# Values of a pair of heads move from the end of an even slot to the middle of the next odd one

## The edit

On PE, `values` leaves the end of even slots 2 to 16 and is called in the middle of odd slots 3 to 17, behind the two turns. The wait of `turn_b` for the copied values of the pair before goes from even heads to odd heads. On ACT, in odd slots from 3 on, the order copy of the values, copies of the turned probabilities, exponentials becomes exponentials, copy of the values, copies of the turned probabilities; in even slots and in slot 1 it stays. The three blocks become functions with the same instructions.

```diff
@@ ScalarE
-                if h >= 3 and h % 2 == 1 and h <= HEADS + 1:
-                    pair = (h - 3) // 2
-                    if pair == 0:
-                        sc.wait_ge(scanned, 2)
-                    sc.wait_ge(o_done, pair + 1)
-                    if pair >= 1:
-                        sc.wait_ge(o_ready, pair)
-                    sc.activation(o_raw, o_bank, ACT.Copy).then_inc(o_copied, 1)
-                if 1 <= h <= HEADS:
...
-                if 0 <= h < HEADS:
+                def exponentials():
...
+                def turned_out():
+
+                    m = MISC["att"] + 4 * (h - 1)
+                    sc.wait_ge(ta_done, h)
+                    if h >= 3 and h % 2 == 1:
+                        sc.wait_ge(o_done, (h - 1) // 2)
+                    sc.activation(pTa[(h - 1) % 2], misc(m + 2)[:, :], ACT.Copy).then_inc(misc_free[(m + 2) % 4], 1)
+                    sc.wait_ge(tb_done, h)
+                    sc.activation(pTb[(h - 1) % 2], misc(m + 3)[:, 0:256], ACT.Copy).then_inc(misc_free[(m + 3) % 4], 1)
+
+                def values_out():
+
+                    pair = (h - 3) // 2
+                    if pair == 0:
+                        sc.wait_ge(scanned, 2)
+                    sc.wait_ge(o_done, pair + 1)
+                    if pair >= 1:
+                        sc.wait_ge(o_ready, pair)
+                    sc.activation(o_raw, o_bank, ACT.Copy).then_inc(o_copied, 1)
+
+                odd = h >= 3 and h % 2 == 1
+                if 1 <= h <= HEADS and not odd:
+                    turned_out()
+                if 0 <= h < HEADS:
+                    exponentials()
+                if odd and h <= HEADS + 1:
+                    values_out()
+                if odd and h <= HEADS:
+                    turned_out()
@@ TensorE, turn_b
-                if h >= 2 and h % 2 == 0:
-                    pe.wait_ge(o_copied, h // 2)
+                if h >= 3 and h % 2 == 1:
+                    pe.wait_ge(o_copied, (h - 1) // 2)
@@ TensorE, slot i
-                    turn_a(h - 1)
-                    turn_b(h - 1)
-
-                mid = turns if 1 <= h <= HEADS else None
+                    if h <= HEADS:
+                        turn_a(h - 1)
+                        turn_b(h - 1)
+                    if h >= 3 and h % 2 == 1:
+                        values((h - 3) // 2)
+
+                mid = turns if 1 <= h <= HEADS + 1 else None
...
-                if 2 <= h <= HEADS and h % 2 == 0:
-                    values(h // 2 - 1)
```

## The computation

```python
p_c = masked_softmax(s_c, mask_c)
o_c = jnp.einsum('bqgjc,bcgd->bqgjd', p_c.astype(vc.dtype), vc)
...
p_s = masked_softmax(s_s, mask_s[:, :, :, None, :])
o_s = jnp.einsum('bqgjk,bgqkd->bqgjd', p_s.astype(vsel.dtype), vsel)
...
p_w = masked_softmax(s_w, mask_w[None, :, None, None, :])
o_w = jnp.einsum('bqgjk,bkgd->bqgjd', p_w.astype(vw.dtype), vw)
o = gb[:, :, 0] * o_c + gb[:, :, 1] * o_s + gb[:, :, 2] * o_w
```

## Baseline

| | |
|---|---|
| median of 3 runs | 480.28 us (480.24 to 480.38) |
| profiled execution, own time | 480.44 us |
| its span in the trace | 478.7 us |
| PE busy | 472.9 us (99%) |
| PE weight loads busy | 408.1 us (85%) |
| DVE busy | 354.7 us (74%) |
| ACT busy | 283.2 us (59%) |
| PE's share of the chain that ended last | 97% |
| granted PE clock, mean | 1.0 of full speed |

### One profiled run, no edit

One profiled execution on the slowest core, in us unless ns is written; L12 is line 12 of the kernel. 1 busy time (PEld: TensorE's weight loads), 2 busy tenths in 40 slices (PEclk: granted clock), 3 DMA queues, 4 the chain that ended last, 5 costly groups with the idle time before them and its releaser, 6 DMA issues.

```text
span 478.7 us, 7293 instructions
## 1 busy us (share of the span) xinstructions
PE 472.9 (99%) x2768; PEld 408.1 (85%) x2768; DVE 354.7 (74%) x632; ACT 283.2 (59%) x457; POOL 16.3 (3%) x27
## 2 busy tenths in 40 slices
PE   7999999999999999999999999999999999999997
PEld 6998997788999878888878888888888888888886
DVE  4999899798898886765845757877777777764332
ACT  5655886778777896666653435755555555443320
POOL 2000210230000000000000000000000000000000
PEclk9999999999999999999999999999999999999999
DMA  8745979624242445343343451755545555554502
GB/s 312 272 164 202 370 298 276 249 89 167 96 166 101 151 163 215 99 167 116 148 159 123 159 203 60 266 199 207 209 176 177 179 187 200 205 197 177 175 1 88
DMA packets 12993, 85.78 MB, mean 179 GB/s; under 512 B 1568, under 2 KB 1824, under 8 KB 3104
## 3 DMA queue, kind: packets, MB, share of 16 engines
q1 hardware_dynamic: 12240, 82.65, 48.4%
q0 software_dynamic: 432, 2.10, 1.6%
q10 hardware_dynamic: 288, 0.58, 0.3%
HBM read 83.22 MB, written 1.05 MB: 176 GB/s over the span
## 4 chain that ended last, share of the span: by engine, by line
PE 97%; DMA 1%; DVE 1%; POOL 0%; issue 0%; DVEq 0%
PE bank L1135 19%; PE bank L1137 18%; PE bank L1136 18%; PE bank L1168 16%; PE bank L1171 8%; PE bank L1353 2%; PE bank L1251 2%; PE bank L1385 2%; PE bank L1596 1%; PE bank L1362 1%; PE bank L1285 1%; DMA xs<-x_dram 1%; PE bank L1437 1%; PE bank L1389 1%; PE bank L1372 1%; PE bank L1397 1%
## 5 line engine op out<-in xcount | busy, mean ns | idle before, releaser
L697 DVE TENSOR_TENSOR w_lo<-raw,w_hi 128x2048 fp32r<-128x2048 f32 x72 | 164.8, 2290 | 50.4 <-ACT w_hi L380 50.0
L380 ACT ACTIVATE w_hi<-raw 128x2048 fp32r<-128x2048 f32 x72 | 138.0, 1917 | 46.8 <-PE bank L1137 40.9
L1168 PE MATMUL bank<-h_hl,w_hi 128*128 128x512 f32 x336 | 80.3, 391 | 0.0
L1168 PEld LDWEIGHTS bank<-h_hl,w_hi 128*128 128x128 f32 x336 | 61.7, 188 | 11.9
L1135 PE MATMUL bank<-w_hi,h_hl 128*128 128x512 f32 x160 | 63.7, 398 | 0.0
L1137 PE MATMUL bank<-w_hi,h_hl 128*128 128x512 f32 x160 | 62.4, 390 | 0.0
L1136 PE MATMUL bank<-w_lo,h_hl 128*128 128x512 f32 x160 | 62.4, 390 | 0.0
L1135 PE MATMUL bank<-w_hi,act 128*128 128x512 f32 x150 | 59.0, 394 | 0.1
L1137 PE MATMUL bank<-w_hi,act 128*128 128x512 f32 x150 | 58.5, 390 | 0.0
L1136 PE MATMUL bank<-w_lo,act 128*128 128x512 f32 x150 | 58.4, 389 | 0.0
L1171 PEld LDWEIGHTS bank<-h_hl,w_lo 128*128 128x128 f32 x336 | 43.1, 191 | 1.6
(11 more groups left out here) (250 smaller groups left out, 734.3 us busy)
## 6 DMA issues: line engine op xcount, KB each, us to landing
raw<-stream_dram SPq DMA_DIRECT2D x72, 1024.0 KB, 4.8
w<-stream_dram SPq DMA_DIRECT2D x4, 1024.0 KB, 8.8
raw<-stream_dram SPq DMA_DIRECT2D x2, 512.0 KB, 7.0
act<-act POOLq DMA_DIRECT2D x2, 512.0 KB, 12.6
xs<-x_dram POOLq DMA_DIRECT2D x1, 1024.0 KB, 5.3
out_dram<-xs SPq DMA_DIRECT2D x3, 256.0 KB, 2.0
xs<-x_dram ACTq DMA_DIRECT2D x1, 512.0 KB, 5.3
xs<-x_dram SPq DMA_DIRECT2D x1, 512.0 KB, 5.1
```

Of the source, the lines that this page charges most:

```text
L380: sc.activation(w_hi[:, i % HL, :], raw[:, i % RAW, :], ACT.Copy).then_inc(hi_ready, 1)
L697: ve.tensor_tensor(w_lo[:, i % HL, :], raw[:, i % RAW, :], f(w_hi[:, i % HL, :]), ALU.subtract).then_inc(lo_ready, 1)
L1168: ins = pe.matmul(acc(u + mt)[:, :], w_hi[:, s, c:c + P], a_hl[:, k, :, :].rearrange("p x s -> p (x s)"), start=n == 0, stop=n == 2 * KC - ...
```

## Forecast, written ahead of the run

TensorE was taken as the bound, with no arithmetic removed; joints of -0.1 to +0.2 us a pair, -0.8 to +1.4 for eight, most likely about nothing, and no cost from new waits gave 480.2 us, range 479.0 to 481.4.

## On the chip

New time over old: 1.008, so slower.

The changed kernel takes 484.18 us (median of 6 runs, 483.84 to 484.76) against 480.27 us for the kernel before (6 runs): a ratio of 1.008, 95% interval 1.0069 to 1.0091. It is 3.9 us slower. The profiled execution took a span of 482.3 us, against 478.7 us.

The account below looks back on a forecast made before the run.

Parts of the forecast that it names:

- TensorE bounds the kernel here: Attention stage: TensorE's matmuls follow one another while VectorE and ScalarE wait, so only its own sequence or a new wait changes the time.
- New waits: Last pair: values end half a slot before the projection reading them; 1.28 us needed, 2.8 us available, so in time.
- the reordering should cost TensorE nothing: Odd slots: ScalarE's exponentials run while TensorE computes the values, so ScalarE's changed order adds no TensorE time.
- The joints: Entries and exits of the moved values block: losses sum to -0.1 to +0.2 us a pair, -0.8 to +1.4 for eight.
- The new entry behind the turns: Values starting right behind the turns, a short transpose covering four waits and the weight load: loss of 0.1 to 0.35 us.
- the two old joints of 0.09: 0.09 us lost entering the values, 0.09 more at the matmul behind the turns (0.48 against 0.39); the change removes both.
- The way to a slower end: Behind the turns, all eight pairs: whole 0.35 us idle bare, one 0.09 returning; 8 x 0.26, 2.1 us, 482.4 us.

## Afterwards

### Why the prediction was wrong

It forecast 480.2 us and most likely no change that could be measured; the kernel took 484.18, outside the range of 479.0 to 481.4.

The main cause: at the end of slots 20 and 22, TensorE reaches the next head's scores 1.8 us earlier than before, because the values no longer stand ahead of them, and must wait there for ScalarE's exponentials of the head before (and in slot 23, for about 1 us, for a tanh that ScalarE does behind them). From the scores of head 4 to those of head 8 the changed kernel took 35.08 us instead of 31.46, 3.6 of the 3.9 us. The other 0.3 is the same wait in small, at the scores of head 3. With only the two pairs of these slots put back, the kernel took 480.45 us, against 480.39 for the kernel before.

Why there: about the start of those two even slots ScalarE also has a Gelu of the other mixer to do, with a table load of 1.28 us to it and another back to the exponential. With a Tanh in its place, and so without the loads, the changed kernel took 481.05 us and the kernel before 479.92: about 2.8 of the 3.9 us need the loads, and 1.1 come without them.
The page "ScalarE: Activation LUTs" of the Trainium skill, section "What ACT_TABLE_LOAD costs", gives 1283 ns for the load and some 1380 ns of drain beside it, 2.66 us for a switch. The trace agrees on the load (1.28 us) and shows no such drain here: the load started at 149.67, when the activation ahead of it ended at 149.66, and the Gelu followed at 150.97.

Point by point:

- "TensorE bounds the kernel here", and ScalarE waits for it. True of the stretch whose rows were read, from 180 us on, where ScalarE is busy for 9.4 of 15.5 us (181.0 to 196.5). Not true of the two stretches ahead of it, where ScalarE is busy for 14.6 and 14.7 of 16. One pair was taken for all eight, and so the next step could go wrong.
- "New waits", looked for at the last pair. The step that failed: it put new waits in TensorE's sequence at nothing, and they cost 3.9 us. It looked for a wait behind the values (who needs them) and found, rightly, none: the last pair's copy and split took 1.29 us and nothing waited. It did not ask what now comes up earlier in their old place. The scores need the PSUM banks that the exponentials free, and the 1.8 us of values were the gap that let ScalarE finish.
- In odd slots "the reordering should cost TensorE nothing". Right, and more than that: with ScalarE's old order alone put back in the changed kernel, it took 486.28 us, not 484.18. But the slots that lost were the even ones, where the order is as before and no values run beside it.
- The joints (what TensorE loses where one kind of work follows another), "between -0.1 and +0.2 us a pair". Right: a pair without a wait for ScalarE costs 15.53 us instead of 15.56. The new entry behind the turns, estimated at 0.1 to 0.35 us, costs 0.18, and the two old joints of 0.09 are gone. The sum's own upper end, 1.4 us and so 481.7, lay above the top of the stated range; the measured time is beyond both.
- The way to a slower end, 0.26 us in each of eight pairs for 482.4 us. Wrong in kind: the time was lost in one lump at each of two places, with a rest of 0.3 us at the scores of head 3, and not at the joints.

How far ScalarE's later start adds to it was not measured by itself. An estimate from the two traces: the Gelu's load starts 0.26 us behind the scores of head 4 (149.67 and 149.41), where it started 0.09 ahead of them (149.23 and 149.32), and ScalarE does not pause from there to the exponentials; so 0.35 of the 1.8 us lost in slot 20 may be due to it. With the two pairs of slots 20 to 23 put back it started as late (0.21 behind), and nothing was lost there.

### What to carry to other kernels

Work that moves off a place was also a delay there. Ask what comes up next at the old place, what it waits for, and how late that is: here the block of 1.8 us kept the scores behind a ScalarE that was as late. And read this in every slot that differs from the steady one; a window view by stretch shows in three lines where the engine that had slack has none.

### What was not expected of the hardware

A 64-column weight load right behind two transposes left the weight loader idle for 0.17 us, less than behind a stream of 512-column matmuls (0.35 us). That did not make the entry cheaper: in the starts of TensorE's matmuls 0.18 us was lost behind the transposes and 0.09 behind the stream. And Tanh behind the exponentials needed no table load, while Gelu took 1.28 us each way.
